# Choosing steps between the two column halves of a gathered group

## What was changed

TensorE's function that runs the steps beside a group becomes a generator that yields after each step. In a V stage the first step of the group is run after the left half's four matmuls, and all the others after the right half's, behind the mark `vm`. In a U stage all steps run at once, as before. The other engines' programs stay as they are. The steps per group come from this table (name, first and last step, first and last group of the stage), which isn't changed:

```diff
@@ -1155,11 +1155,13 @@
                             dense(n)
                         else:
                             ext(n)
+                        yield
 
             for st, t in STAGES:
                 if st == "U":
                     for k in range(NB):
-                        beside_gathers(st, t, k)
+                        for _ in beside_gathers(st, t, k):
+                            pass
                     P.wait_ge(*at["wgt", t])
                     turn("w_t", t, w_[:, t, :], ("w_c", t))
                     continue
@@ -1170,13 +1172,17 @@
                     four = [gathered("V", t, 4 * m + j) for j in range(4)]
                     for i, landed in four:
                         P.wait_ge(*landed)
+                    between = beside_gathers(st, t, m)
                     for hf in range(2):
                         for j, (i, landed) in enumerate(four):
                             c0 = 64 * (4 * (m % 4) + j) + 32 - m
                             ins = e.matmul(PS[hf][32 * j:32 * j + 32, :], lhsT=win[:, c0:c0 + 32],
                                            rhs=gs[i][:, hf * 512:(hf + 1) * 512], start=(m == 0), stop=(m == 31))
+                        if hf == 0:
+                            next(between, None)
                     ins.then_inc(*P.mark("vm", t, 4 * m + 3))
-                    beside_gathers(st, t, m)
+                    for _ in between:
+                        pass
```

## The computation

```python
def block(xb):                                        # 128 tokens
    q = (xb @ w_query).reshape(TOKEN_BLOCK, P_HEADS, 2, P_HALF)
    s = jnp.einsum('thpk,hpnk->thpn', q, sub_keys).astype(jnp.float32)
    sv, si = lax.top_k(s, P_TOPK)
...
    fv, fpos = lax.top_k(cand, P_TOPK)
    eidx = jnp.take_along_axis(cidx, fpos, axis=-1)
    g = jax.nn.softmax(fv, axis=-1)
    u = u_tab[eidx]
    act = jax.nn.gelu(jnp.einsum('td,thkd->thk', xb, u).astype(jnp.float32), approximate=False)
    return jnp.einsum('thk,thkd->td', (g * act).astype(xb.dtype), v_tab[eidx])
```

## Baseline

| what | before |
|---|---|
| median of 3 runs | 2383.73 us (2382.71 to 2390.73) |
| the profiled execution's own time | 2380.86 us |
| its span in the profile | 2379.0 us |
| TensorE matmuls busy | 2103.4 us, 88% of the span |
| VectorE, ScalarE, GpSimd busy | 1313.9, 641.8, 896.6 us |
| granted TensorE clock, mean | 0.929 of full speed |

### Its profile

One profiled execution on the slowest core, in us unless ns is written; L12 is line 12 of the kernel. 1 busy time (PEld: TensorE's weight loads), 2 busy tenths in 40 slices (PEclk: granted clock), 3 DMA queues, 4 the chain that ended last, 5 costly groups with the idle time before them and its releaser, 6 DMA issues.

```text
span 2379.0 us, 31482 instructions
## 1 busy us (share of the span) xinstructions
PE 2103.4 (88%) x12505; PEld 1576.9 (66%) x12505; DVE 1313.9 (55%) x2926; ACT 641.8 (27%) x1077; POOL 896.6 (38%) x821
## 2 busy tenths in 40 slices
PE   9999899999999997999999888999898789857476
PEld 8776879889887875888888654577785445311111
DVE  4865576776456467659788865689662223300000
ACT  4345332322454333331111143521111334200000
POOL 0500000000000000104567566666676666666764
PEclk9999999999999999999999988899999888967887
DMA  5111244444222210227999999989999999999997
GB/s 199 54 36 71 89 186 178 177 177 160 91 70 106 71 54 18 89 98 275 361 416 417 378 334 339 330 326 403 417 405 419 370 350 345 338 381 365 372 379 275
DMA packets 147059, 590.04 MB, mean 248 GB/s; under 512 B 16336, under 2 KB 16465, under 8 KB 134241
## 3 DMA queue, kind: packets, MB, share of 16 engines
q0 software_dynamic: 110592, 402.70, 44.6%
q1 hardware_dynamic: 35136, 178.80, 19.9%
q10 hardware_dynamic: 1184, 6.53, 0.7%
HBM read 584.29 MB, written 3.67 MB: 247 GB/s over the span
## 4 chain that ended last, share of the span: by engine, by line
PE 26%; DVE 15%; POOL 14%; issue 8%; another core or an unknown queue 3%; DMA 3%; ACT 2%; DVEq 0%; POOLq 0%; ACTq 0%
DVE cols L2005 6%; POOL big L2698 6%; PE ps L1176 5%; PE ps L1125 4%; PE ps L570 4%; POOL Aj L2698 4%; PE ps L572 4%; PE ps L571 4%; PE ps L1112 2%; POOL hres L2698 2%; POOL raw L2698 1%; DMA big<-vtab,big 1%; DMA big<-utab,cols 1%; PE ps L1139 1%
## 5 line engine op out<-in xcount | busy, mean ns | idle before, releaser
L1112 PE MATMUL ps<-rowb,raw 128*128 128x256 f32 x2048 | 461.9, 387 | 19.6 <-DMA raw<-ucols 15.1
L1112 PEld LDWEIGHTS ps<-rowb,raw 128*128 128x128 f32 x2048 | 391.5, 194 | 87.6 <-issue 17.7
L2620 POOL TENSOR_TENSOR small<-small,cols 128x1 f32<-128x1 f32 (+3 forms) x33 | 28.7, 871 | 885.4 <-DVE small L1621 387.3
L1176 PE MATMUL ps<-big,cols 128*32 128x512 f32 x932 | 274.7, 720 | 36.1 <-issue 30.5
L2698 POOL DMA_INDIRECT big<-vtab,big x233 | 227.8, 978 | 123.3 <-issue 62.8
L1176 PE MATMUL ps<-Aj,cols 128*32 128x512 f32 x516 | 188.7, 699 | 65.0 <-issue 56.0
L2698 POOL DMA_INDIRECT big<-utab,cols x139 | 181.5, 1306 | 84.0 <-issue 38.3
L2005 DVE CUSTOM_DVE_ANT_0 cols<-big 128x1024 bf16<-128x1024 f32 x139 | 167.8, 1226 | 44.6 <-DMA big<-utab,cols 34.1
L2058 DVE TENSOR_TENSOR cols<-cols,ps 128x512 f32<-128x512 f32 x64 | 43.8, 688 | 252.1 <-remote 144.6
L2544 ACT ACTIVATE Aj<-ps 128x512 f32<-128x512 f32 x64 | 68.0, 1066 | 404.1 <-PE ps L1112 343.5
L1125 PE MATMUL ps<-Aj,Ir 128*128 128x64 f32 x1024 | 154.6, 297 | 23.5 <-issue 14.7
(11 more groups left out here) (393 smaller groups left out, 4745.6 us busy)
## 6 DMA issues: line engine op xcount, KB each, us to landing
raw<-ucols SPq DMA_DIRECT2D x128, 512.0 KB
raw<-ff SPq DMA_DIRECT2D x32, 1024.0 KB, 4.9
raw<-w SPq DMA_DIRECT2D x24, 1024.0 KB, 4.8
raw<-ada SPq DMA_DIRECT2D x24, 1024.0 KB, 4.8
raw<-wo SPq DMA_DIRECT2D x8, 1024.0 KB, 4.9
raw<-wq SPq DMA_DIRECT2D x8, 1024.0 KB, 4.8
hres<-x SPq DMA_DIRECT2D x8, 512.0 KB, 5.7
big<-vtab,big POOLq DMA_INDIRECT x233
```

What stands on the lines that cost most here:

```text
L1112: ins = e.matmul(PS[b][:, c:c + 256], lhsT=un[j % NU][:, k, :], rhs=h2T[k // 4][:, k % 4, :], start=(k == 0), stop=(k == 7))
L1176: ins = e.matmul(PS[hf][32 * j:32 * j + 32, :], lhsT=win[:, c0:c0 + 32], rhs=gs[i][:, hf * 512:(hf + 1) * 512], start=(m == 0), stop=(m == ...
L2620: return e.tensor_tensor(dst, src, mh[0:p, 0:n], ALU.pow)
```

## Expected

In the second table's first stage DMA (share 0.89) and TensorE (183.40 of 216.00 us busy) were close limits; in its second, transfers (0.97). 2383.7 less 4 us gain, with 0 for later release, gave 2380 us, range 2369 to 2391.

## On the chip

The edit cost 0.59% of the run time.

The changed kernel is slower: 2396.59 us median (2393.14 to 2403.13, 10 runs) against 2382.45 us for the kernel before, measured beside it; ratio 1.0059, 95% interval 1.0045 to 1.0073, some 14 us. Its profiled execution took 2397.83 us, with a span of 2396.0 us. Both traces hold the same 31482 instructions.

What follows compares the result with a forecast made beforehand.

Steps and rivals of the forecast that it cites:

- no clear change: Whole kernel: a time within 0.3% of before, chance 0.57; faster by over 0.3% had 0.25, slower 0.18.
- what the later release costs: Group's four slots given back one step later: GpSimd's waiting for them mostly hides behind queued transfers, so 0 us.
- 1.5 us of matmuls: Length of the step by which slots are given back later: 0.39 and 1.06 us of matmuls, about 1.5 us.
- The gain that was forecast: First stage of the second table: about half of TensorE's 8.5 us waits for ScalarE comes off, some 4 us.
- The way to the other side: Each GpSimd wait grows by the whole step, the ring runs dry: 10 to 13 times 1.5 us, about 2400 us.
- the second stage on that table (V1): Transfers are the limit at DMA share 0.97; a TensorE that waits less only meets them sooner: 0 us.
- VectorE's ranking: Sets the first stage's end; a gather of the next stage waits 12.2 us for it, so the rest doesn't gain.

## Looking back

### Why the prediction was wrong

The forecast was 2380 us, with no clear change as the likeliest case; measured were 2396.59 us, 14 us slower than before.

**The step that failed: what the later release costs.** The prediction took 0 us for giving the four slots back one step later, because most of GpSimd's waiting was said to hide behind queued transfers. The loss hangs on this release. With the interleaving kept, but the slots given back behind the left half (in V0, the first stage that gathers rows of the second table, the right half then read a resident tile, and that part of the sum is left out), the kernel took 2379.9 us, ratio 1.0010 (0.9991 to 1.0030), where the change has 1.0059 (1.0045 to 1.0073). The same early release without the interleaving gave 1.0024 (0.9999 to 1.0049), so it isn't a gain that covers a cost. And the waiting didn't hide: in the first 18 groups of V0 GpSimd waited 33.5 us for slots instead of 23.8, TensorE waited 6.4 us for transfers instead of 1.6, and with the early release these were 25.4 and 0 us.

The later release isn't the whole cause by itself. With TensorE's order untouched, but a refill delayed until the first step behind a group, the ratio was 1.0029 (1.0014 to 1.0043); delayed until the last step, 1.0027 (1.0011 to 1.0043), though the refills then began 7.30 us after a group's first matmul on the mean of the first 18 groups, against 6.40 us in the changed kernel and 4.72 us before. So the main cause is both together: a step between the halves, with the slots held across it.

**How it went wrong: a step was priced by its work and not by its waits.** The step was taken as 1.5 us of matmuls. But a choosing step waits for ScalarE's and VectorE's part of earlier steps, and a wait ahead of the release holds the slots too. In the changed kernel's fourth group the right half began 7.7 us after the left half had ended, the slots were held for 10.7 us, and GpSimd stood still for 7.79 us. ScalarE wasn't slow there: it had stood idle for 11.51 us, waiting for a mark of TensorE's own earlier matmuls. Before, such a wait fell behind the release, and the refills went on beside it. In the first 18 groups of the stage the DMA share fell from 0.92 to 0.83, and they took 121 us instead of 111.

**The gain that was forecast did not come.** Half of TensorE's 8.5 us of waits for ScalarE was to come off the end. They went up instead, to 10.3 us in V0: the wait at the index step from 6.3 to 9.4 us, the one at the products down from 2.2 to 0.9 us. The even spacing changes little in the chain: between a step and the next but one, which needs its buffer, lie two half groups and one step, before as after. And in 9 of the first 18 groups the step that moved was no choosing step, since the table puts a scoring step or a transpose of ids first there; the choosing steps of these groups, where there are any, stay behind the right half.

**What was seen rightly.** The way to the other side was named: the release grows by a step, the ring runs dry, 15 to 20 us, about 2400 us. It came at 14 us, though not by an even 1.5 us at each of 10 to 13 waits: three of the first 18 groups held their slots for over 9 us in the trace, where none had held them for more than 4.2 us before. In the second stage on that table (V1), where the DMA share is 0.97 before and 0.98 after, nearly nothing changed, as forecast, and VectorE's ranking still sets when the stage after V0 begins (a wait of 11.2 us instead of 12.2). That is no fixed end, though: the ranking works on scores that TensorE makes in V0, and the gather behind it started 17.4 us later (1575.92 instead of 1558.51 us), 3.9 us of them from ahead of V0.

**What stays open.** What the later release costs alone is not settled. The 0.29% and 0.27% are about half of the loss and clear of zero, but two kernels that hold no slot for longer, with the early release alone (1.0024) and with one slot more alone (1.0015, 0.9998 to 1.0033), stand nearly as high. The rest needs the release and the interleaving together, and how it arises isn't settled either. It isn't simply that the ring is too short: with one slot more the changed kernel had no wait for a transfer left in the first 18 groups of the stage, and was slower still (1.0105, 1.0084 to 1.0126, in 4 runs). The traces show one thing beside it: in the last 14 groups of that stage the granted clock was 0.82 in the changed kernel and 0.85 with the slot, and TensorE was busy for 85.99 and 84.91 us, against a clock of 0.87 and 77.67 us before and 0.96 and 76.16 us with the early release. With the change in all groups but the first 18, it was 0.85 and 83.57 us. So the longer busy time comes where these groups are interleaved and hold their slots; why the clock was lower there was not tried.

The loss isn't spread evenly either. The interleaving in the first 18 groups of V0 alone gave 1.0027 (1.0012 to 1.0042), everywhere else alone 1.0011 (0.9991 to 1.0032). In the traces V0, from its first matmul to the end of its last, took 9 us and 3 us more in these two, and 12 us more with the whole change, so most of what V0 loses arises in its first 18 groups.

### What to carry to other kernels

Before a step is moved ahead of the mark that gives buffers back, look in the trace at what that step waits for: a wait ahead of the mark holds the buffers for its whole length, so the hold is that long and not as long as the step's own work (10.7 us here, for a step of about 1.5 us). What such a hold costs has to be measured: refills that began 7.30 us after a group's first matmul went with a loss of 0.27% where nothing lay between the halves, refills at 6.40 us with 0.59% where a step did. Work that may wait belongs behind the release, even where the engine itself does the same in the same time. A deeper ring is not a sure remedy; here it removed the waits for transfers and not the loss.

### What the hardware showed beside it

TensorE's marks can reach other engines long after the recorded end of a matmul, in both kernels. In the changed kernel the matmuls that one of ScalarE's one-hot steps waited for (TensorE's spreading of an index, L1139, and the products that free a buffer, L1125), and then that step itself (start us, us, instruction, idle before it):

```profile
1375.99 0.40 PE L1139 MATMUL ps<-big,small 128*128 128x128 bf16 x4
1376.22 1.06 PE L1125 MATMUL ps<-Aj,Ir 128*128 128x64 f32 x8
...
1386.23 0.69 ACT L2561 ACTIVATE Ir<-ps,cols 128x512 f32<-128x512 f32 x1 [11.51 <-remote]
```

ScalarE began only at 1386.23 us, after 11.51 us of idle time, about 9 us after their recorded end at 1377.28. The same step in the kernel before:

```profile
1371.17 0.94 PE L1125 MATMUL ps<-Aj,Ir 128*128 128x64 f32 x7
1372.66 0.22 PE L1125 MATMUL ps<-Aj,Ir 128*128 128x64 f32 x1 [0.55 <-issue]
...
1375.88 0.69 ACT L2555 ACTIVATE Ir<-ps,cols 128x512 f32<-128x512 f32 x1 [3.15 <-remote]
```

It began at 1375.88 us, 3 us after their recorded end at 1372.88. The Trainium skill says on the page Perfetto Trace Analysis, in the section on the Tensor Engine Instruction, that the end of a matmul in the profile is estimated, and that the mark follows only when PSUM has acknowledged all bytes. The traces agree in so far as the mark came in this place about 9 us behind the estimated end; what held it up no run here shows.
